# Attention half of a two-layer hybrid encoder: the 17 query blocks in another order

**Profile.** One profiled execution on the slowest core, in us unless ns is written; L12 is line 12 of the kernel. 1 busy time (PEld: TensorE's weight loads), 2 busy tenths in 40 slices (PEclk: granted clock), 3 DMA queues, 4 the chain that ended last, 5 costly groups with the idle time before them and its releaser, 6 DMA issues. The chain is left out here.

```text
span 4010.7 us, 57011 instructions
## 1 busy us (share of the span) xinstructions
PE 3583.2 (89%) x17620; PEld 1679.4 (42%) x17620; DVE 2646.0 (66%) x6168; ACT 2326.2 (58%) x4386; POOL 1007.2 (25%) x1712
## 2 busy tenths in 40 slices
PE   5999999985889889999769999999768898899997
PEld 3555555541333333343335555555413333333433
DVE  7666666657676677666276666676576767675652
ACT  5333333327788888877253333333277888888762
POOL 0100100013543333334100100000145433333341
PEclk8999999997899899999979999999978999999998
DMA  5111111115201000011151111111152010000111
GB/s 186 39 40 39 38 39 40 40 23 142 75 23 38 24 23 21 23 36 41 38 190 39 38 41 39 38 40 39 28 138 78 18 40 21 23 21 23 37 41 39
DMA packets 168514, 194.54 MB, mean 49 GB/s; under 512 B 76576, under 2 KB 114464, under 8 KB 168288
## 3 DMA queue, kind: packets, MB, share of 16 engines
q1 hardware_dynamic: 168288, 192.01, 15.8%
HBM read 130.57 MB, written 61.36 MB: 48 GB/s over the span
## 5 line engine op out<-in xcount | busy, mean ns | idle before, releaser
L1444 ACT ACTIVATE signs<-sc,mid 128x1152 bf16<-128x1152 f32 (+14 forms) x720 | 974.7, 1354 | 276.3 <-POOL mid L1500 265.8
L362 PE MATMUL PJ<-w_in_hi,hTh 128*128 128x512 f16 (+2 forms) x2176 | 813.6, 374 | 33.1 <-DVE w_in_lo L858 33.1
L363 PE MATMUL PJ<-w_in_lo,hTh 128*128 128x512 f16 (+2 forms) x2176 | 812.2, 373 | 0.0
L365 PE MATMUL PJ<-w_in_hi,hTl 128*128 128x512 f16 (+3 forms) x1904 | 705.8, 371 | 0.0
L1349 PE MATMUL PV<-pt,va_p 128*65 128x512 f32 x1088 | 583.9, 624 | 67.4 <-ACT pt L1424 59.7
L1497 POOL TENSOR_SCALAR dlt<-cnta,stp 128x1 f32<-128x1 f32 (+1 forms) x720 | 291.4, 405 | 1073.0 <-ACT signs L1444 1069.6
L1592 DVE SCALAR_TENSOR_TENSOR sc<-rl,iwb,sc 128x512 f32<-128x512 f32 (+4 forms) x602 | 422.1, 717 | 209.7 <-ACT rl L1415 202.7
L1529 DVE CUSTOM_DVE_ANT_0 junkb<-AX,mneg 128x512 bf16<-128x512 f32 (+4 forms) x720 | 412.2, 601 | 72.4 <-PE AX L1294 52.5
L1500 POOL TENSOR_SCALAR mid<-mid,dlt,stp 128x1 f32<-128x1 f32 (+1 forms) x720 | 436.3, 606 | 75.6
L1415 ACT ACTIVATE rl<-AX 128x512 f32<-128x512 f32 (+5 forms) x688 | 347.1, 531 | 79.2 <-PE AX L1307 73.7
L1424 ACT ACTIVATE pt<-LG 128x512 f32<-128x512 f32 (+2 forms) x612 | 329.6, 553 | 95.6 <-PE LG L1334 93.0
(11 more groups left out here) (264 smaller groups left out, 5850.5 us busy)
## 6 DMA issues: line engine op xcount, KB each, us to landing
yt<-y_d SPq DMA_DIRECT2D x32, 512.0 KB, 3.5
out<-xr SPq DMA_DIRECT2D x32, 512.0 KB, 2.6
w_in_hi<-in SPq DMA_DIRECT2D x40, 256.0 KB, 5.1
w_stage<-in SPq DMA_DIRECT2D x40, 256.0 KB, 4.3
x<-in SPq DMA_DIRECT2D x16, 512.0 KB, 3.8
w_in_lo<-in SPq DMA_DIRECT2D x32, 256.0 KB, 5.9
y_d<-ga SPq DMA_DIRECT2D x32, 256.0 KB, 2.0
q<-q_d SPq DMA_DIRECT2D x32, 256.0 KB, 2.8
```

The lines of the kernel that those rows point to most:

```text
L362: mm(out, hTh[:, par, c, 0:T], weights(g, c, wh), start=(c == 0), stop=False)
L363: mm(out, hTh[:, par, c, 0:T], weights(g, c, wl), start=False, stop=False)
L365: last = mm(out, hTl[:, par, c, 0:T], weights(g, c, wh), start=False, stop=(c == DC - 1))
L1444: A(signs[p][0:T, 0:W], sc[u % 3][0:T, 0:W], ACT.Sign, scale=-1.0, bias=small[u % 3]["mid"][0:T, :], accum_out=small[u % 3]["cnta"][0:T, : ...
```

**Timings so far.**

| | before |
|---|---|
| time, median of 3 (lowest to highest) | 4007.61 us (4006.83 to 4009.12) |
| the profiled execution: its time, its span | 4012.47 us, 4010.7 us |
| TensorE matmul busy | 3583.2 us (89%) |
| VectorE busy | 2646.0 us (66%) |
| ScalarE busy | 2326.2 us (58%) |
| GpSimd busy | 1007.2 us (25%) |
| mean granted TensorE clock | 0.945 |

**Computes.**

```python
def dsa_block(q, qi, w, qpos, k_all, v_all, ki_all, topk):      # topk = 256
    sc = jnp.einsum('bthd,bsd->bths', qi, ki_all)                # indexer, 8 heads
    sc = jnp.einsum('bths,bth->bts', jax.nn.relu(sc), w)
    admissible = (kpos[None, :] // CHUNK) <= (qpos[:, None] // CHUNK)
    sc = jnp.where(admissible[None], sc, -jnp.inf)
    vals, idx = lax.top_k(sc, topk)
    ...
    logits = jnp.einsum('bthgd,btshd->bthgs', qg, kg) * (HEAD_DIM ** -0.5)
    p = jax.nn.softmax(jnp.where(valid, logits, -jnp.inf), axis=-1)
    return jnp.einsum('bthgs,btshd->bthgd', p, vg)
...
for l in range(2):          # each layer: projection and recurrences, then attention and output projection
    y = jnp.concatenate([ya, yb, yc], axis=-1)
    out = x + jnp.einsum('btm,md->btd', y, w_out)
```

**Modification.** One line: the order in which the attention half of both layers takes the blocks (NB is the sample block). All work on each block stays as it is; `plan` computes each engine's order anew from it.

```diff
-            seq = [0, 1, 3, 8, 11, 9, 10, 12, 14, 13, 15, NB, 7, 6, 5, 4, 2]
+            seq = [1, 0, 3, 5, 7, 4, 6, 10, 12, 9, 11, 13, 14, 15, NB, 8, 2]
```

**Estimate beforehand.** ScalarE, then VectorE, were taken to bound the opening, with TensorE starved, and TensorE the end of the half. Logits 12 to 20 us earlier, less 5 us late, net some 13 us per layer, 26 in all: 3982 us, range 3940 to 4026.

**Outcome.** The kernel needs nearly the same time, 0.33% less.

| | before | after |
|---|---|---|
| time, median of 15 runs each, side by side | 4005.85 us | 3993.04 us |
| ratio, 95% interval | | 0.9967 (0.9959 to 0.9974) |
| the profiled execution: its time, its span | 4012.47, 4010.7 us | 3993.04, 3991.3 us |
| TensorE matmul busy (17620 records each) | 3583.2 us | 3567.7 us |
| ScalarE busy | 2326.2 us | 2328.3 us |

The change saves 12.8 us, a third of a per cent. One of the 15 executions after, at 4060.33 us, was in a slower state and is left out of the ratio. The profiled pair lies 19.4 us apart in span, since the profiled execution of before is itself 6.6 us over its median; layer 0's attention half ends some 7 us earlier, and the rest comes in layer 1.

The account below looks back on a forecast made before the run.

Parts of the forecast that it names:

- a move that the forecast had counted as a loss: Late stretch: 8 and 2 follow 15 and the sample, where light blocks had kept TensorE full; within 5 us given back.
- Block 3's logits 12 to 20 us earlier: Opening of the attention half: block 3's first logits, at 1012.40 us before, come 12 to 20 us earlier.
- Fewer scoring tiles beside block 3's maxima: Opening: 16 fewer scoring tiles for the blocks beside 3, 8.5 us of ScalarE and 11.5 us of VectorE.
- the shorter counts of the block searched beside it: Opening: the 24 counts of block 3's companion narrow from 1152 to 768 keys, some 8 us more.
- From an early block 3 to less work at the low clock and the whole gain: Opening: earlier block 3, block 5 close behind, less low-clock work; net some 13 us per layer after the late loss.
- the 5 us booked for a late sample: Late stretch: the sample's small steps have few indexer matmuls to fill their gaps; 5 us given back, 8 and 2 following.
- The way to the other side: Heavy blocks 10 to 15 unbroken, ScalarE-limited, sample gaps open: 12 us lost per layer, 4032 us; slower by over 0.2%: 0.24.

**Why the prediction was right in its direction and half right in its size.**

The forecast was 3982 us, 26 us to be saved, 0.6% under the 4007.61 us it started from; measured was 0.33% (3993.04 against 4005.85 us), inside the range. The step that failed is the one that named the cause, so the right direction owes something to luck: the gain came from a move that the forecast had counted as a loss.

**Block 3's logits 12 to 20 us earlier: right, 14.5 us.** The forecast had two parts. Fewer scoring tiles beside block 3's maxima did 11.4 of the 14.5 us, if the count of tiles is what shortened it: from mask to copy of the row it was 28.4 us before, with 19 tiles on VectorE, and 17.1 us after, with 9. The other part, 8 us for the shorter counts of the block searched beside it (768 keys in place of 1152), is a term far too large: the mask came 3.1 us earlier, and 2.2 us of that is the earlier start of the search (its first operation, L1602, at 920.46 and 918.22 us), which leaves 0.9 us for the counts.

**From an early block 3 to less work at the low clock and the whole gain: this step failed.** I took an earlier milestone for saved time. TensorE's idle time in the opening shrank by 2.7 us only; it had done 28 matmuls fewer when it got there, and its mean granted clock up to there was 0.73 before and 0.71 after. With the changed opening alone (1, 0, 3, 5, 7, then the order of before) the first logits were as early and the kernel took 4021.25 us against 4009.96 us, 0.3% slower. Exchanging blocks 0 and 1 alone gave a ratio of 0.9991 (0.9982 to 1.0000).

**The main cause is block 8 out of the run of heavy blocks, to behind the sample.** The forecast had booked that move under the losses. Moving 8 alone in the order of before gave 3994.91 us against 4004.25 us, ratio 0.9976 (0.9966 to 0.9985), which is most of the measured gain; putting 8 alone back in the changed order gave 4076.03 us against 4007.95 us, ratio 1.0167 (1.0154 to 1.0181). In the run each block's stage, the stretch from the start of its attention to the next block's, also carries later blocks' scoring and search. In layer 0 the run took 646.0 us for eight blocks before and 568.2 us for seven after, 77.8 us less; in the two orders with 8 alone moved it was 74.4 and 69.7 us. On average a block of the run takes 80 to 82 us. TensorE is busy about nine tenths of it and ScalarE about 86% (488.85 of 568.18 us after), and TensorE's longest waits there are for ScalarE (21.7 us for `pt` of the attention, 22.1 us for `rl` of the scoring, after), so neither is full. Behind the sample the long searches are over: block 8's stage took 39.6 us, TensorE busy 39.15 of them at full clock. These two numbers are not two prices of the same work. Block 8's own stage in the run was 69.3 us, and of the 260 matmul records that left the run only 168 stand in its late stage; the rest stand in front. How the saving is made is less sure than that it is made: TensorE's idle time in the half fell by 9.8 us in layer 0 and rose by 2.4 us in layer 1, where the same 3700 matmuls took 15.8 us less.

The move does not pay in every order. With 8 behind the sample and light block 5 in its place, between 3 and 11, the kernel took 4002.72 us against 4004.25 us, ratio 0.9998 (0.9988 to 1.0007): the stage of 5 took 82.0 us, with TensorE idle for 22.5 of them and at clock 0.81.

The Trainium skill, on its page Perfetto Trace Analysis, section Optimization Strategy, says that a kernel can have several regimes with another most-contended engine in each, and that interleaving them may help. The first half shows here: in the opening ScalarE is the busier (69.85 of 95.95 us, TensorE 51.10), in the run TensorE (517.47 of 568.18). On the second these runs go both ways: orders of the same blocks took from 0.9956 to 1.0182 of the time before.

**What was given back: the 5 us booked for a late sample were put in the wrong place.** The sample follows 15 in both orders, and its stage is 44.4 us after and 43.6 us before. Moved in among the heavy blocks it took 90.7 us, and the kernel 4073.78 us against 4009.96 us. The giving back is in front: 3, 5, 7, 4 and 6 take 286.1 us there against 243.9 us in their old places, 42.3 us of layer 0. Of these, 33.9 us are more matmul work in the same stages, 116 records more, for later blocks, and 8.4 us are idling: TensorE idled 12.5 us in block 3's stage and 16.1 in those of 7, 6, 5, 4 before, 28.6 us in all, and 37.0 us in the stages of the same five blocks after. With the light blocks in front the late block 8 then has a shorter stage, 39.6 us against 60.4 us when it was moved alone; the two orders end within each other's intervals (0.9967 and 0.9976), so what the light blocks in front add to the move of 8 is not settled.

**The way to the other side, 4032 us by an unbroken run of heavy blocks limited by counts:** the run was as I feared, 81 us a block, but it had been so before. The order within it made no difference that shows: with 11, 9, 10, 12, 14, 13, 15 the changed kernel took 3989.23 us, ratio 0.9956 (0.9942 to 0.9969).

Two things stay open. Why light blocks in front and 8 in the run together lose so much (1.7%) is seen in the stages but not taken apart: against the kernel before, the stages of the five light blocks are 50.9 us longer in layer 0, the run 8.1 us and the opening 11.6 us shorter. With block 8 early and 5, 7, 4, 6 just ahead of the heavy blocks, and again only block 2 behind the sample, the kernel took 4084.39 us against 4009.96 us (1.8% more). And each order also gives each engine another fixed interleaving by the builder's assumed costs; how much of a stage's length is that, and how much is the work itself, was not separated, as no run held the interleaving fixed.

**What to carry to other kernels.**

In a pipeline whose blocks load two engines unevenly, cut the trace at one event per block and compare the stages of two orders. Count the instructions in each stage before you call a shorter one a saving: here block 8's stage went from 69.3 to 39.6 us, but of the 260 matmuls that left the heavy run with it only 168 stood in its new stage. A medium block is worth trying behind the last long search, where TensorE works without gaps, and what then stands in its old place counts as well (0.9976 with a heavy block there, 0.9998 with a light one). An event that comes earlier is a gain only if the idle time up to it shrank; count what had been done by then.

**What the runs showed of the hardware that was not expected.**

TensorE's granted clock has a part in a change that leaves every matmul as it is. In the profiled pair the span shrank by 19.4 us; TensorE was busy 15.5 us less for the same 17620 matmul records, at a mean granted clock of 0.948 against 0.945, and idle 3.9 us less. With block 8 alone moved the profiled clock was 0.951, and with 5 put in its place 0.941, where the gain was lost. Whether the clock caused that or followed the idling was not separated. In the changed kernel's slice from 960 to 980 us, 13 matmul records in 20 us went with a granted clock of 0.57, most of it the lower level of 1.2 GHz; in the stages where it was busy throughout (44.36 of 44.36 us, 39.15 of 39.61) it had 1.00, the level of 2.4 GHz. The Trainium skill, page TensorE: Matmul & The Clock Gate, section Part 1: The HAM clock gate, says that "the default state is throttled, and activity releases the throttle"; these slices agree. The same stage of block 2 at the end of the half, TensorE busy 42.31 of 50.36 us in layer 0 at clock 0.90, was shorter in layer 1 with busy 40.70 of 48.74 us at 0.93: the same 173 matmul records, 1.6 us less by the clock alone.

```profile
3928.36:3977.10 48.74, 40.70 (x173) 17.68 (x171) 10.94 (x22) 8.84 (x15) 0.00 (x0) 0.93 0.04 16
```

That row is the changed kernel's last stage in layer 1, by stretch; its partner is the last row of the stages after.
